# Loading and splitting the first quarters of x and of two weight pairs in another order and another layout

**Profile.** One profiled execution on the slowest core, in us unless ns is written; L12 is line 12 of the kernel. 1 busy time (PEld: TensorE's weight loads), 2 busy tenths in 40 slices (PEclk: granted clock), 3 DMA queues, 4 the chain that ended last, 5 costly groups with the idle time before them and its releaser, 6 DMA issues.

```text
span 635.9 us, 8797 instructions; the slowest of 8 cores (595.4 to 635.9 us)
## 1 busy us (share of the span) xinstructions
PE 623.2 (98%) x3556; PEld 535.0 (84%) x3556; DVE 278.0 (44%) x433; ACT 225.8 (36%) x354; POOL 147.7 (23%) x140
## 2 busy tenths in 40 slices
PE   8899999999999999999999999999999999999995
PEld 4788897797988888888888788899899998888884
DVE  3767243634222313232231433247438576536662
ACT  6546224313122202132210322236565366543432
POOL 0000007524230211440030501010018994000000
PEclk9999999999999999999999999999999999999998
DMA  8640013001200101110012020076554555566631
GB/s 243 230 131 1 0 68 133 0 27 42 67 0 2 67 1 66 33 35 1 17 51 67 0 68 1 1 256 224 186 190 146 174 185 196 197 189 218 222 99 66
DMA packets 18514, 62.00 MB, mean 98 GB/s; under 512 B 2082, under 2 KB 3106, under 8 KB 18466
## 3 DMA queue, kind: packets, MB, share of 16 engines
q1 hardware_dynamic: 18178, 60.84, 29.3%
q10 hardware_dynamic: 288, 0.52, 0.2%
HBM read 60.31 MB, written 1.05 MB: 96 GB/s over the span
## 4 chain that ended last, share of the span: by engine, by line
PE 94%; DMA 2%; issue 1%; ACT 1%; DVE 1%; POOL 1%; SPq 0%; POOLq 0%; ACTq 0%
PE bank L1428 16%; PE bank L1435 13%; PE bank L1437 13%; PE bank L1436 13%; PE bank L1430 7%; PE bank L1391 5%; PE bank L1393 5%; PE bank L1392 5%; PE bank L1501 4%; PE bank L1476 4%; PE bank L1484 2%; DMA first_x_raw<-x_parts 1%; PE bank L1357 1%; PE bank L1359 1%; PE bank L1358 1%
## 5 line engine op out<-in xcount | busy, mean ns | idle before, releaser
L1428 PE MATMUL bank<-first_w_r,first_x_r 128*128 128x512 f32 x448 | 160.6, 408 | 0.0
L1435 PE MATMUL bank<-first_x_r,first_w_r 128*128 128x256 f32 (+1 forms) x416 | 147.3, 354 | 2.2 <-POOL first_w_r L1027 1.1
L1437 PE MATMUL bank<-first_x_r,first_w_r 128*128 128x256 f32 (+1 forms) x416 | 138.6, 333 | 1.6 <-issue 1.6
L1436 PE MATMUL bank<-first_x_r,first_w_r 128*128 128x256 f32 (+1 forms) x416 | 138.4, 333 | 0.0
L1430 PE MATMUL bank<-first_w_r,first_x_r 128*128 128x256 f32 x392 | 109.9, 280 | 0.0
L1428 PEld LDWEIGHTS bank<-first_w_r,first_x_r 128*128 128x128 f32 x448 | 81.1, 188 | 16.8 <-issue 2.1
L1435 PEld LDWEIGHTS bank<-first_x_r,first_w_r 128*128 128x128 f32 x416 | 79.0, 190 | 14.0 <-issue 5.2
L1436 PEld LDWEIGHTS bank<-first_x_r,first_w_r 128*128 128x128 f32 x416 | 79.0, 190 | 10.4 <-issue 3.6
L1437 PEld LDWEIGHTS bank<-first_x_r,first_w_r 128*128 128x128 f32 x416 | 78.9, 190 | 9.9 <-issue 2.0
L926 ACT ACTIVATE core_a<-bank 128x512 f32<-128x512 f32 (+2 forms) x40 | 19.7, 491 | 171.9 <-PE bank L1476 171.9
L1430 PEld LDWEIGHTS bank<-first_w_r,first_x_r 128*128 128x128 f32 x392 | 74.1, 189 | 4.3 <-issue 2.2
(11 more groups left out here) (164 smaller groups left out, 952.9 us busy)
## 6 DMA issues: line engine op xcount, KB each, us to landing
first_raw<-w_all SPq DMA_DIRECT2D x56, 512.0 KB, 3.8
core_raw<-w_all SPq DMA_DIRECT2D x36, 512.0 KB, 3.9
core_x_raw<-x_parts SPq DMA_DIRECT2D x8, 512.0 KB, 8.2
first_x_raw<-x_parts SPq DMA_DIRECT2D x4, 512.0 KB, 9.2
first_raw<-w_first SPq DMA_DIRECT2D x4, 512.0 KB, 10.4
core_x_raw<-x_parts SPq DMA_DIRECT2D x4, 256.0 KB, 3.6
core_u<-x_rows SPq DMA_DIRECT2D x2, 512.0 KB, 5.3
core_w_s<-w_s SPq DMA_DIRECT2D x1, 512.0 KB, 7.2
```

Of the source, the lines that this page charges most:

```text
L1428: ins = pe.matmul(halves, x_hi, m.ring_both[:, :, pair, k], start=start, stop=stop)
L1435: pe.matmul(place, w_hi, hi, start=start, stop=False)
L1436: pe.matmul(place, w_hi, lo, start=False, stop=False)
L1437: ins = pe.matmul(place, w_lo, hi, start=False, stop=stop)
```

**Old kernel.**

| what | value |
|---|---|
| median of 3 runs | 637.95 us (637.48 to 642.33) |
| the profiled execution's own time | 637.68 us |
| its span, core 2 | 635.9 us |
| spans of cores 0, 1, 3, 4 | 629.4, 602.3, 614.8, 615.9 us |
| spans of cores 5, 6, 7 | 595.4, 603.5, 631.7 us |
| granted clock, cores 0 and 2 | 0.978, 0.997 of full speed |
| busy on core 2: PE, DVE, ACT, POOL | 98%, 44%, 36%, 23% |
| core 2, 8 to 16 us: DMA | 312 GB/s |

**Reference program.**

```python
def rms_norm(x, gain):
    xf = x.astype(jnp.float32)
    y = xf * lax.rsqrt(jnp.mean(xf * xf, axis=-1, keepdims=True) + EPS)
    return (y * gain.astype(jnp.float32)).astype(x.dtype)

# x: (1, 2048, 1024) float32, 8 heads of 128
h = rms_norm(x, norm_in[layer])
proj = jnp.einsum('bsd,de->bse', h, w_in[layer])
u_a, v_a, z_a, q_b, k_b, v_b, z_b, gate_a, gate_b = jnp.split(proj, SPLIT_POINTS, axis=-1)
...
y_a = chunked_spatial_gating(u_a, v_a, w_s[layer], b_s[layer]) * jax.nn.silu(z_a)
y_b = stick_breaking_attention(heads(q_b), heads(k_b), heads(v_b)).reshape(bsz, seq, B_WIDTH)
y_b = y_b * jax.nn.silu(z_b)
p_a = jnp.einsum('bse,ed->bsd', y_a, w_o_gmlp[layer])
p_b = jnp.einsum('bse,ed->bsd', y_b, w_o_sb[layer])
merged = jax.nn.sigmoid(gate_a) * p_a + jax.nn.sigmoid(gate_b) * p_b
x = x + jnp.einsum('bsd,de->bse', merged, w_out[layer])
return rms_norm(x, norm_final)
```

**Change tried.** The pairs K0, K1 and (for the head) the next two weights are laid side by side, row tile by row tile. K0 and K1 come in four pieces of 2 KB a partition (256 KB each), each ahead of the chunk of x that it goes with; the first chunk of x comes in two pieces. ScalarE and VectorE split piece by piece, and TensorE waits by row tile in the first chunk. The pair V0, V1 is stored so that its first slot holds both weights' first four row tiles, and its product waits for the second slot only at its half. Squares 1 and 2 are made on GpSimd. The first tile-by-tile product of V, and the second, come before the sums of squares. The core number and the gains are loaded by ScalarE's queue, and the warm-up has 5 matmuls in place of 9.

```diff
-WARM_MATMULS = 9
+FIRST_SPLITS = PARTS + 2
+POOL_SQUARES = [1, 2]
+WARM_MATMULS = 5
+
+def squared(eng, s, c):
+    if c in POOL_SQUARES:
+        eng.wait_ge(s.pool_squared, POOL_SQUARES.index(c) + 1)
+    else:
+        eng.wait_ge(s.act_squared, c + 1 - sum(x < c for x in POOL_SQUARES))
+
+def staged(c):
+    return CHUNK_K * (c + 1) if c < PARTS else PARTS * CHUNK_K + c - PARTS + 1
...
-            if t == 0:
-                order[1], order[2] = order[2], order[1]
...
-                ev += mm + [("split", w[2]), ("split", w[3])] * (t == 0) + [("ss", t)]
-                ev += v[0] + x[0] + splits
+                ev += mm + [("split", w[2]), ("split", w[3])] * (t == 0)
+                ev += v[0] + v[1] + [("ss", t)] + x[0] if t == 0 else [("ss", t)] + v[0] + x[0]
+                ev += splits
                 if t == 0:
-                    ev += v[1] + v[2] + x[1] + scaled + v[3] + read[0] + read[1] + x[2] + read[2] + read[3]
+                    ev += v[2] + x[1] + scaled + v[3] + read[0] + read[1] + x[2] + read[2] + read[3]
...
-def load_first(sp, first, s, x_parts, w_first, gains):
+def load_first(sp, first, s, x_parts, w_first):
...
-    sp.dma_start(first.gains, gains).then_inc(s.gains_loaded, 16)
+    def load_weight_parts(c):
+        part = w_first[c // 2][:, c % 2 * CW:(c % 2 + 1) * CW].rearrange("p (k c) -> p k c", k=CHUNK_K)
+        sp.dma_start(first.weight_parts[c], part).then_inc(s.first_w_loaded[c], 16)
+
     for c, place in enumerate(first.x_raw):
-        sp.dma_start(place, x_parts[c]).then_inc(s.x_loaded[c], 16)
-        if c < 2:
-            load_weight(c)
+        load_weight_parts(c)
+        if c == 0:
+            sp.dma_start(place[:, 0:CW], x_parts[c][:, 0:CW]).then_inc(s.first_x_loaded, 16)
+            sp.dma_start(place[:, CW:], x_parts[c][:, CW:]).then_inc(s.x_loaded[c], 16)
+        else:
+            sp.dma_start(place, x_parts[c]).then_inc(s.x_loaded[c], 16)
...
+    def split_parts(c):
+        act.wait_ge(s.first_w_loaded[c], 16)
+        act.activation(first.w_hi_parts[c], first.weight_parts[c], ACT.Copy).then_inc(s.w_hi_done, 1)
...
     act.wait_ge(s.gains_loaded, 16)
+    split_parts(0)
     split_x(0)
-    split(0)
+    split_parts(1)
     square(0)
     split_x(1)
-    split(1)
-    square(1)
+    split_parts(2)
     split_x(2)
-    square(2)
+    split_parts(3)
     split_x(3)
+    square(3)
     split(2)
     split(3)
-    square(3)
...
-    rest_of_x(0)
-    rest_of_weight(0)
-    rest_of_x(1)
-    rest_of_weight(1)
+    for c in range(PARTS):
+        rest_of_parts(c)
+        rest_of_x(c)
     add_square(1)
-    rest_of_x(2)
+    rest_of_weight(2)
     add_square(2)
-    rest_of_x(3)
-    rest_of_weight(2)
     rest_of_weight(3)
     add_square(3)
...
+def square_first(pool, first, s):
+    for c in POOL_SQUARES:
+        pool.wait_ge(s.x_loaded[c], 16)
+        pool.tensor_tensor(first.squares[(c - 1) % 2], first.x_raw[c], first.x_raw[c], ALU.mult).then_inc(s.pool_squared, 1)
...
+            if kind == "vv":
+                weight_ready(j, w - 1)
+            elif w > 1:
+                weight_ready(j, w)
+        if kind == "vv" and part == PARTS // 2:
             weight_ready(j, w)
-        if kind == "k" and i == 0:
-            pe.wait_ge(s.x_lo_done, plan.runs.index(run) * PARTS + part + 1)
+        if w < 2 and run == plan.runs[0]:
+            pe.wait_ge(s.w_lo_first, part + 1)
+        if kind == "k" and i == 0 and run != plan.runs[0]:
+            pe.wait_ge(s.x_lo_done, staged(plan.runs.index(run) * PARTS + part))
...
+            if kind == "k" and i == 0 and run == plan.runs[0]:
+                pe.wait_ge(s.x_lo_done, k + 1)
             if kind == "vv":
-                pair = slice(plan.slot_of[w] - 1, plan.slot_of[w] + 1)
+                both = m.ring_pairs[:, :, plan.slot_of[w] // 2, k]
...
-            sp.dma_start(core_sb[0:1, 0:1], core_id).then_inc(s.core_loaded, 16)
...
             set_consts(pool, first, s)
+            square_first(pool, first, s)
...
+            act.dma_start(core_sb[0:1, 0:1], core_id).then_inc(s.core_loaded, 16)
+            act.dma_start(first.gains, gains).then_inc(s.gains_loaded, 16)
             act.wait_ge(s.warm_set, 1)
```

More of the change, by code:

```diff
@@ L517, in place @@
             self.raw_before.append(held.get(name))
-            loads[name] = loads.get(name, self.unused > 0 and name in RAWS[self.x_weights:FIRST_WEIGHTS]) + 1
+            loads[name] = loads.get(name, -1 if w < 2 else self.unused > 0 and name in RAWS[self.x_weights:FIRST_WEIGHTS]) + 1
             self.raw_count.append(loads[name])
@@ L525, in place @@
             assert not (self.pair and V <= source < V + HEADS and source % 2) or self.slot_of[w] == self.slot_of[w - 1] + 1
+            assert not (self.pair and V <= source < V + HEADS and source % 2) or self.slot_of[w] % 2
     def splits_at(self, event, done, behind=0):
@@ L550, in wait_rest @@
         if i < self.x_weights:
-            eng.wait_ge(s.w_lo_first, i + 1)
+            eng.wait_ge(s.w_lo_first, PARTS + i - 1)
         elif i < self.early_splits:
@@ L573, in __init__ @@
         assert all(plan.at["w_hi0"] == plan.at["raw0"] + FIRST_WEIGHTS * KT * P for plan in plans)
[L574 to L579, removed]
+        raw, ring = words("raw", FIRST_WEIGHTS * KT * P, "raw0"), words("w", 2 * FIRST_WEIGHTS * KT * P, "raw0", F32R)
+        raw_pairs = raw.rearrange("p (g k c) -> p g k c", g=FIRST_WEIGHTS // 2, k=KT)
+        self.ring_pairs = ring.rearrange("p (h g k c) -> p h g k c", h=2, g=FIRST_WEIGHTS // 2, k=KT)
+        self.weight_parts, self.w_lo_parts, self.w_hi_parts = (
+            [x[:, c * CHUNK_K:(c + 1) * CHUNK_K] for c in range(PARTS)]
+            for x in (raw_pairs[:, 0], self.ring_pairs[:, 0, 0], self.ring_pairs[:, 1, 0]))
+        self.pair_lo, self.pair_hi = ([self.ring_pairs[:, half, 0, :, i * P:(i + 1) * P] for i in range(2)] for half in range(2))
+        raw, ring = raw.rearrange(by_k, s=FIRST_WEIGHTS, k=KT), ring.rearrange("p (h s k c) -> p h s k c", h=2, s=FIRST_WEIGHTS, k=KT)
+        self.weights, self.w_lo, self.w_hi = ([x[:, i] for i in range(FIRST_WEIGHTS)] for x in (raw, ring[:, 0], ring[:, 1]))
         self.sum = words("first_sum", CHUNK_K * CW)
@@ L604, in __init__ @@
         late = range(early, len(plan.raw_late) if plan.split_own else early)
-        self.ring_hi, self.ring_both = first.ring_hi, first.ring_both
+        self.ring_pairs, self.pair_hi, self.pair_lo = first.ring_pairs, first.pair_hi, first.pair_lo
         self.w_hi, self.w_lo = (ring[:early] + [words(f"{x}{i}", KT * P, by_k, F32R, k=KT) for i in late]
@@ L675, in __init__ @@
         self.ones_set = sem("ones_set")
+        self.first_x_loaded = sem("first_x_loaded")
+        self.first_w_loaded = [sem(f"first_w_loaded{c}") for c in range(PARTS)]
         self.x_hi_done = sem("x_hi_done")
         self.x_lo_done = sem("x_lo_done")
-        self.act_squared = sem("act_squared")
+        self.act_squared, self.pool_squared = sem("act_squared"), sem("pool_squared")
         self.squares_added = sem("squares_added")
@@ L745, in split @@
         act.activation(first.w_hi[w], first.weights[w], ACT.Copy).then_inc(s.w_hi_done, 1)
+    def split_parts(c):
+        act.wait_ge(s.first_w_loaded[c], 16)
+        act.activation(first.w_hi_parts[c], first.weight_parts[c], ACT.Copy).then_inc(s.w_hi_done, 1)
     def split_x(c):
-        act.wait_ge(s.x_loaded[c], 16)
         for k in range(CHUNK_K):
-            ins = act.activation(first.x_hi[:, c * CHUNK_K + k], by_tile(first.x_raw[c][:, k * CW:(k + 1) * CW]), ACT.Copy,
-                                 scale=first.gain_in[:, c * CHUNK_K + k:c * CHUNK_K + k + 1])
-        ins.then_inc(s.x_hi_done, 1)
+            if (c, k) == (0, 0):
+                act.wait_ge(s.first_x_loaded, 16)
+            elif c == 0 or k == 0:
+                act.wait_ge(s.x_loaded[c], 16)
+            act.activation(first.x_hi[:, c * CHUNK_K + k], by_tile(first.x_raw[c][:, k * CW:(k + 1) * CW]), ACT.Copy,
+                           scale=first.gain_in[:, c * CHUNK_K + k:c * CHUNK_K + k + 1]).then_inc(s.x_hi_done, 1)
     def square(c):
@@ L760, in split_first, with rest_of_parts @@
     act.wait_ge(s.gains_loaded, 16)
+    split_parts(0)
     split_x(0)
-    split(0)
+    split_parts(1)
     square(0)
     split_x(1)
-    split(1)
-    square(1)
+    split_parts(2)
     split_x(2)
-    square(2)
+    split_parts(3)
     split_x(3)
+    square(3)
     split(2)
     split(3)
-    square(3)
 def rest_of_first(dve, first, s):
     def rest_of_x(c):
-        dve.wait_ge(s.x_hi_done, c + 1)
         for k in range(CHUNK_K):
             at = c * CHUNK_K + k
-            ins = dve.scalar_tensor_tensor(first.x_lo[:, at], by_tile(first.x_raw[c][:, k * CW:(k + 1) * CW]),
-                                           first.gain_in[:, at:at + 1], first.x_hi[:, at].bitcast(F32), ALU.mult, ALU.subtract)
-        ins.then_inc(s.x_lo_done, 1)
+            dve.wait_ge(s.x_hi_done, at + 1)
```

(64 more changed lines are left out.)

**Outcome.** The kernel needs nearly the same time, 0.49% more.

The changed kernel takes 642.08 us (median of 9 runs, 639.22 to 657.1) against 637.95 us before (median of 9 in the same sessions). The ratio is 1.0049, with a 95% interval of 1.0031 to 1.0066: about 3 us slower, where 3.7 us less was forecast. The ratio leaves out four runs of the changed kernel at 653 to 657 us, in which cores 0 and 1 were granted about 0.93 of the clock, and one of before at 651.58 us. Core 2 still sets the end in the profiled run.

The account below looks back on a forecast made before the run. Core 2's head was taken to set the end: its loss of 13.7 us would become 6.9 (start) + 0.3 (inside K) + 2.8 (V's weights) = 10.0, saving 3.7 us, for 634.3 us, range 631.3 to 637.0.

Parts of the forecast that it names:

- What bounds the kernel: Whole kernel: core 2 sets the end, TensorE 98% busy after its head, so every microsecond the head gives back reaches the end.
- TensorE starts near 6.9 us: Head of core 2: warm-up cut from 18 to 10 instructions ends near 6.9 us and TensorE starts there, against 11.53 before.
- the first quarter to be ready near 6.5 us: Head of core 2: 256 KB of weights and 256 KB of x instead of 1 MB, copies about 0.65 us a row tile.
- a second weight not yet made ready: Inside K on core 2, kernel before: 1.61 us issue gap, read as the second weight still having to be made ready.
- Perhaps 0.3 us lost: Inside K: a 768 KB quarter takes 2.5 us, its 12 products 2.7 us, so transfers keep up; K ends near 18.
- The sums of squares behind two V tiles: Between K and K's second run: the forecast named no cost for moving the sums; its loss held no term for it.
- GpSimd's squares: Head: two squares on GpSimd free ScalarE, but the last square waits for VectorE's first addition, with the splits behind it.
- The waits for V's weights, 2.8 us: After K: V's first rest at 19.6 us, the second at 22.0, so TensorE waits 1.8 and then 1.0 us.
- The way to a slower kernel that was named: Core 0's head: slower 2 KB pieces, longer wait for x, low clock kept, 639 us; slower by over 1% given 0.04.

**Why the prediction was wrong.**

**What bounds the kernel: right.** Core 2 was to carry whatever its head, the first 45 us, gains or loses to its end. It did: the second run of K started 4.33 us later there, and the span grew by 4.4 us.

**The step that failed: TensorE starts near 6.9 us.** The forecast took the first quarter to be ready near 6.5 us and the warm-up's end to be all that TensorE waited for. That start was worth 4.6 us. The first product started at 11.57 us, as before (11.53). Two things stood in its place.

- The data weren't there. The first parts were ready near 9.9 us in place of 6.5. Loads in flight together share the engines, and a smaller first piece does not land in proportion: even with nothing but the first 768 KB in flight they took until 7.4 us. In the changed kernel ScalarE also waited for the gains, 6.5 us from issue to landing where they had 1.8 us before, as they were issued behind bulk loads; but with the gains first in line the parts were still ready only near 9.9 us, held by the pieces themselves.
- TensorE's own instructions weren't there. It branches to its core's program right ahead of the first product, and the 16 KB block behind the branch comes through the same busy DMA engines, starting at 8.80 us. This is what set the start, and so the main cause of the missing gain; behind it the data would have held the product to about 10 us. With K's first 48 products put ahead of the branch, the first started at 10.18 us, on its data, where a kernel with the same head behind the branch, on the same chip, started at 11.70; a stand of 5.19 us appeared right behind the branch. In the changed kernel itself core 0, whose program comes first in the code and for which no block was fetched before 43 us, started at 9.72 us, on its data; the other seven cores started 2.7 to 2.8 us behind the start of their block. The Trainium skill ("Runtime: NRT & Kernel Launch", Instruction fetch mechanics) states that a taken branch makes the engine wait for the fetch of its target; the trace agrees, with the 5.19 us.

Of the 4.6 us, lifting the block alone is worth 1.4 to 1.6. The other 3 need earlier data as well; earlier data alone, with the block still at 8.80 us, would by the fixed distance have given nothing, which is argued and was not run. Moving the branch was no cure: with K ahead of it the wait moved to V, and K's second run started at 44.55 us instead of 42.28.

The next block made the gap inside K, 2.06 us (1.61 before). The forecast had read it as a second weight not yet made ready and counted it as won. In the kernel before that weight was complete at 14.9 us, ahead of the gap (16.56 us), so this reading was wrong. With eight more warm-up matmuls the gap came eight products earlier, which fits a boundary in the instruction stream and no arrival.

**"Perhaps 0.3 us lost" inside K: the main cause of the slowdown.** The forecast let the 48 products of K run at full clock and lose 0.3 us to late pieces. No late piece held them: they stood 2.06 us for instructions, and some 16 of them ran at 1.2 GHz, 0.43 us apart in place of 0.23: 3.2 us. K took 16.70 us in place of 13.97, which is 2.73 of the 4.33 us; the lower clock alone costs more than that, and a little comes back since K waits once and not twice. The clock fell behind stands of 3.34 and 2.06 us. Which part of the change brings it down isn't settled. The kernel before with only the warm-up cut to five stood 2.59 us and kept its clock, the changed kernel with the gains loaded first kept it behind 3.04 us, and with the sums early behind 2.56 us; with K ahead of the branch it fell behind 2.55 us. With nine warm-ups the first slow stretch went and the next stand, 4.30 us, brought one.

**The sums of squares behind two V tiles: not priced.** The change moves them behind a second V tile, and the forecast let them slide for free. They hold the root, the scaling and the read of K's banks, and TensorE waited 1.44 us ahead of the second run of K. With the sums put back alone that wait was gone, and from K's end to the second run took 12.46 us in place of 14.01. This is the second part of the slowdown, 1.56 of 4.33 us. That the time itself falls by it was not shown, as that kernel's gap in K was longer.

**GpSimd's squares: an effect overlooked, off the path.** A pair of x rests on VectorE took 4.06 us beside two passes of GpSimd, which overlap it for 3.0 us, and 1.41 us without. With the squares back on ScalarE K still ended within 0.11 us of where it had, and the time was 640.52 us, slower than before by a ratio of 1.004, where it was 1.0049 with the squares on GpSimd; the two intervals overlap. The Trainium skill ("GPSIMD Engine Reference", Key points) says that GpSimd shares its SBUF interfaces with VectorE and that instructions with two SBUF inputs contend; the trace agrees, by the 2.65 us.

**The waits for V's weights, 2.8 us: not met on core 2.** Their rests were made at 24.2 and 26.5 us and not at 19.6 and 22.0. K ended so late that V began without a gap all the same, at 28.11 us. On core 0, where K ends at 23.4 us and the sums' input comes at 27.9, TensorE waited 4.67 us for it (0.49 before). On core 2 the same wait showed once K ended at 22.3 us with the sums ahead of V: 6.28 us, 5.5 of them for this input. On cores 3 to 7 the waits for V's weights came to 0.6 to 1.1 us.

**The way to a slower kernel that was named** was core 0 at half clock, to 639 us. The slower outcome came, but from core 2; core 0's span stayed below it, at 633.1 us.

**What to carry to other kernels.**

Ahead of cutting a first load into quarters, look at when the engine's own instruction blocks come: behind a branch they queue with the bulk loads, and here seven of eight cores started 2.7 to 2.8 us behind them, whatever their data did. A landing time read under a full queue is the time of all that is in flight, not of its own bytes. And a small product moved earlier or later (here sums of squares) should be followed to every read that waits on it.

**What the runs showed that I had not expected.**

- The start of TensorE's block and its first product keep a distance of 2.7 to 2.9 us in seven of nine kernels, while the block itself moves from 6.92 to 9.31 us. The gap at the next block follows a count of instructions: behind the 14th product with five warm-up matmuls, behind the 6th with nine.
- Two GpSimd passes of 1.9 us over 128x1024, which overlap a VectorE pair for 3.0 us, lengthened it by 2.65 us, nearly as much as they overlap it.
- In 4 to 6 us, when the first 2 KB pieces come, the queue's engines were 91% busy at 108 GB/s, where before they were 56% busy at 221 GB/s; from 8 to 10 us the changed kernel moved 407 GB/s. What holds the first pieces wasn't tried.
